# Encoder trunk: two small start loads issued by ScalarE, and the first norm's turned chunks handed over in pairs

## The edit

ScalarE's program issues the loads of the unit matrix and of g as its first two instructions; SyncE's no longer does. The turned chunks of the first norm are put elsewhere in PSUM: chunk c of tile t lies in bank 4 + c // 2, so that a bank holds one pair of chunks of both tiles, where it held four chunks of one tile. ScalarE and VectorE hand the chunks over pair by pair, on two new semaphores: pair 0 after unit 0, pair 1 after unit 1, pairs 2 and 3 after unit 2 (before: four chunks after unit 0, four after unit 1). TensorE waits for one pair for each unit, and turns the second tile only when all four pairs of the first are split. The count of the old semaphores falls by the first norm's share.

```diff
@@ sync
             sp.dma_start(h[:, 0, :], x[0, 0:P, :]).then_inc(x_in[0], 16)
-            sp.dma_start(cst[:, 0:P], consts[:, 0:P]).then_inc(ident_in, 16)
-            sp.dma_start(g_rows, norm_mix_g[0].rearrange("(c p) -> c p", p=P)).then_inc(g_in, 16)
@@
+        def first_turned(t, c):
+
+            return ps[:, 4 + c // 2, SEQ * t + P * (c % 2):SEQ * t + P * (c % 2) + P]
@@ scalar
-            def first_hi(t, b):
+            def first_loads():
+
+                act.dma_start(cst[:, 0:P], consts[:, 0:P]).then_inc(ident_in, 16)
+                act.dma_start(g_rows, norm_mix_g[0].rearrange("(c p) -> c p", p=P)).then_inc(g_in, 16)
+
+            def first_hi(t, pairs):
 
                 act.wait_ge(g_ok0, 1)
-                act.wait_ge(xt_ps, 2 * t + b + 1)
-                for c in range(4):
-                    ins = act.activation(xh[:, 4 * b + c, P * t:P * t + P], ps[:, 4 + 2 * t + b, P * c:P * c + P],
-                                         ACT.Copy, scale=g_col[:, 4 * b + c:4 * b + c + 1])
-                ins.then_inc(xh_ok, 1)
+                for r in pairs:
+                    act.wait_ge(xt_ps, 2 * t + r // 2 + 1)
+                    for c in (2 * r, 2 * r + 1):
+                        ins = act.activation(xh[:, c, P * t:P * t + P], first_turned(t, c), ACT.Copy,
+                                             scale=g_col[:, c:c + 1])
+                    ins.then_inc(first_h, 1)
@@
+                    first_loads()
                     norm_table(0)
                     norm(0, 0)
                     hi(B, 0)
-                    first_hi(0, 0)
+                    first_hi(0, range(1))
                     hi(B, 1)
-                    first_hi(0, 1)
+                    first_hi(0, range(1, 2))
                     hi(B, 2)
+                    first_hi(0, range(2, 4))
                     norm(0, 1)
                     hi(B, 3)
-                    for b in range(2):
-                        first_hi(1, b)
+                    first_hi(1, range(4))
@@ vector
-            def first_lo(t, b):
-
-                dve.wait_ge(xh_ok, 2 * t + b + 1)
-                for c in range(4):
-                    at = (slice(None), 4 * b + c, slice(P * t, P * t + P))
-                    ins = dve.scalar_tensor_tensor(out=xl[at], in0=ps[:, 4 + 2 * t + b, P * c:P * c + P],
-                                                   scalar=g_col[:, 4 * b + c:4 * b + c + 1], in1=xh[at].bitcast(F32),
-                                                   op0=ALU.mult, op1=ALU.subtract)
-                ins.then_inc(xl_ok, 1)
+            def first_lo(t, pairs):
+
+                for r in pairs:
+                    dve.wait_ge(first_h, 4 * t + r + 1)
+                    for c in (2 * r, 2 * r + 1):
+                        at = (slice(None), c, slice(P * t, P * t + P))
+                        ins = dve.scalar_tensor_tensor(out=xl[at], in0=first_turned(t, c), scalar=g_col[:, c:c + 1],
+                                                       in1=xh[at].bitcast(F32), op0=ALU.mult, op1=ALU.subtract)
+                    ins.then_inc(first_l, 1)
@@
                     lo(B, 0)
-                    first_lo(0, 0)
+                    first_lo(0, range(1))
                     lo(B, 1)
-                    first_lo(0, 1)
+                    first_lo(0, range(1, 2))
                     lo(B, 2)
+                    first_lo(0, range(2, 4))
                     norm(0, 1)
                     lo(B, 3)
-                    for b in range(2):
-                        first_lo(1, b)
+                    first_lo(1, range(4))
@@ tensor
                 for c in range(4):
-                    ins = pe.transpose(ps[:, 4 + 2 * t + b, P * c:P * c + P], hn[:, t, P * (4 * b + c):P * (4 * b + c) + P], ident)
+                    dst = ps[:, 4 + 2 * t + b, P * c:P * c + P] if n else first_turned(t, 4 * b + c)
+                    ins = pe.transpose(dst, hn[:, t, P * (4 * b + c):P * (4 * b + c) + P], ident)
                 ins.then_inc(xt_ps, 1)
 
             def first_tokens(n, base, bank):
 
+                def split_ready(t, r):
+
+                    if n == 0:
+                        pe.wait_ge(first_l, 4 * t + r + 1)
+                    else:
+                        pe.wait_ge(xl_ok, 4 * (n - 1) + 2 * t + r // 2 + 1)
+
                 for r in range(4):
-                    pe.wait_ge(xl_ok, 4 * n + r // 2 + 1)
+                    split_ready(0, r)
                     unit_tokens_tile(base, r, r, bank, 0)
                     if r == 2:
+                        if n == 0:
+                            pe.wait_ge(first_l, 4)
                         for b in range(2):
                             turn(n, 1, b)
                 for r in range(4):
-                    pe.wait_ge(xl_ok, 4 * n + 2 + r // 2 + 1)
+                    split_ready(1, r)
                     unit_tokens_tile(base, r, r, bank + 1, 1)
```

More of the change, by code:

```diff
@@ L232, in build @@
         g_in, g_turned, g_ok0 = sem("g_in"), sem("g_turned"), sem("g_ok0")
+        first_h, first_l = sem("first_h"), sem("first_l")
         ident_in, const_in, vec_in, rw_in = sem("ident_in"), sem("const_in"), sem("vec_in"), sem("rw_in")
@@ L899, in first_columns @@
                 dve.wait_ge(g_ok0, 1)
-            def first_lo(t, b):
-                dve.wait_ge(xh_ok, 2 * t + b + 1)
-                for c in range(4):
-                    at = (slice(None), 4 * b + c, slice(P * t, P * t + P))
-                    ins = dve.scalar_tensor_tensor(out=xl[at], in0=ps[:, 4 + 2 * t + b, P * c:P * c + P],
-                                                   scalar=g_col[:, 4 * b + c:4 * b + c + 1], in1=xh[at].bitcast(F32),
-                                                   op0=ALU.mult, op1=ALU.subtract)
-                ins.then_inc(xl_ok, 1)
+            def first_lo(t, pairs):
[6 more added lines that the diff above has]
+                    ins.then_inc(first_l, 1)
             def norm_lo(n, t, b):
-                dve.wait_ge(xh_ok, 4 * n + 2 * t + b + 1)
+                dve.wait_ge(xh_ok, 4 * (n - 1) + 2 * t + b + 1)
                 at = (slice(None), slice(4 * b, 4 * b + 4), slice(P * t, P * t + P))
@@ L1547, in mixer @@
                         pe.wait_ge(evac_d, evacs(DVE_EVACS, l, 0))
-                        pe.wait_ge(xl_ok, 8 * l + 4)
+                        if l:
+                            pe.wait_ge(xl_ok, 4 * (2 * l - 1) + 4)
+                        else:
+                            pe.wait_ge(first_l, 8)
                         for m in range(BC):
```

## The program it belongs to

```python
def rms_norm(x, g):
    xf = x.astype(jnp.float32)
    y = xf * lax.rsqrt(jnp.mean(xf * xf, axis=-1, keepdims=True) + RMS_EPS)
    return (y * g.astype(jnp.float32)).astype(x.dtype)

def hybrid_mixer(xn, ...):
    proj = xn @ w_in + b_in            # 1024 -> 6144
    ...                                # attention, Fourier, recurrent branch, gates
    return merged @ w_out

for l in range(DEPTH):                 # DEPTH = 2
    h = h + hybrid_mixer(rms_norm(h, norm_mix_g[l]), ...)
    xn = rms_norm(h, norm_ffn_g[l])
    h = h + (swiglu(xn, ...) if l % 2 == 0 else moe_swiglu(xn, ...))
return rms_norm(h, final_g)
```

## The kernel as it stood

| | |
|---|---|
| time, median of 3 runs | 1135.92 us (1135.53 to 1136.58) |
| profiled execution, its own time | 1134.26 us |
| its span | 1132.4 us |
| PE busy | 1108.6 us (98%) |
| DVE busy | 870.5 us (77%) |
| ACT busy | 721.1 us (64%) |
| granted TensorE clock, mean | 0.992 |

### Profiler output for the unedited kernel

One profiled execution on the slowest core, in us unless ns is written; L12 is line 12 of the kernel. 1 busy time (PEld: TensorE's weight loads), 2 busy tenths in 40 slices (PEclk: granted clock), 3 DMA queues, 4 the chain that ended last, 5 costly groups with the idle time before them and its releaser, 6 DMA issues.

```text
span 1132.4 us, 19283 instructions
## 1 busy us (share of the span) xinstructions
PE 1108.6 (98%) x6872; PEld 972.3 (86%) x6872; DVE 870.5 (77%) x1064; ACT 721.1 (64%) x978; POOL 52.5 (5%) x29
## 2 busy tenths in 40 slices
PE   7999999999999999999999999999999999999996
PEld 5989989979999997989989988888788888888884
DVE  5875885865553457666785767999999999999996
ACT  5467664464444445456765356888878788887874
POOL 0200000000000000200000000101010101001010
PEclk9999999999999999999999998999999999999998
DMA  9955445556555756845445569999999999999951
GB/s 284 252 170 163 133 147 189 178 169 209 186 164 172 220 186 170 242 150 183 133 131 187 167 219 371 360 395 340 373 354 360 373 341 386 337 391 335 389 216 40
DMA packets 139500, 276.47 MB, mean 244 GB/s; under 512 B 26608, under 2 KB 26928, under 8 KB 139440
## 3 DMA queue, kind: packets, MB, share of 16 engines
q1 hardware_dynamic: 137136, 267.26, 70.3%
q0 software_dynamic: 2304, 8.39, 2.1%
HBM read 273.52 MB, written 2.10 MB: 243 GB/s over the span
## 4 chain that ended last, share of the span: by engine, by line
PE 84%; DVE 8%; ACT 4%; issue 2%; DMA 2%; SPq 0%; DVEq 0%; ACTq 0%; POOLq 0%
PE ps L1423 26%; PE ps L1425 25%; PE ps L1424 25%; DVE w_lo L880 2%; PE ps L1578 1%; ACT w_hi L501 1%; PE ps L1731 1%; DMA gates<-hn_rows,slot_row 1%; DVE gates L892 1%; PE ps L1804 1%; DMA raw<-in_w_in_dram 1%; PE ps L1606 1%; PE ps L1552 1%; ACT p_t L675 1%; PE ps L1717 1%
## 5 line engine op out<-in xcount | busy, mean ns | idle before, releaser
L880 DVE TENSOR_TENSOR w_lo<-raw,w_hi 128x1024 fp32r<-128x1024 f32 x272 | 330.5, 1230 | 157.4 <-ACT w_hi L501 154.4
L501 ACT ACTIVATE w_hi<-raw 128x1024 fp32r<-128x1024 f32 x272 | 285.9, 1059 | 183.4 <-PE ps L1425 178.1
L1423 PE MATMUL ps<-xh,w_hi 128*128 128x256 f32 x960 | 274.5, 286 | 0.0
L1424 PE MATMUL ps<-xl,w_hi 128*128 128x256 f32 x960 | 271.6, 283 | 0.0
L1425 PE MATMUL ps<-xh,w_lo 128*128 128x256 f32 x960 | 271.6, 283 | 0.0
L1423 PEld LDWEIGHTS ps<-xh,w_hi 128*128 128x128 f32 x960 | 184.1, 192 | 2.6 <-issue 2.1
L1424 PEld LDWEIGHTS ps<-xl,w_hi 128*128 128x128 f32 x960 | 184.1, 192 | 0.4
L1425 PEld LDWEIGHTS ps<-xh,w_lo 128*128 128x128 f32 x960 | 184.0, 192 | 0.0
L1423 PE MATMUL ps<-w_hi,xh 128*128 128x512 f32 x448 | 178.1, 398 | 5.0 <-DVE w_lo L880 2.6
L1424 PE MATMUL ps<-w_lo,xh 128*128 128x512 f32 x448 | 174.8, 390 | 0.0
L1425 PE MATMUL ps<-w_hi,xl 128*128 128x512 f32 x448 | 174.7, 390 | 0.0
(11 more groups left out here) (229 smaller groups left out, 1561.5 us busy)
## 6 DMA issues: line engine op xcount, KB each, us to landing
mix<-in_moe_w_gu_dram SPq DMA_DIRECT2D x112, 512.0 KB, 7.4
raw<-in_w_in_dram SPq DMA_DIRECT2D x96, 512.0 KB, 4.2
raw<-in_moe_w_gu_dram SPq DMA_DIRECT2D x80, 512.0 KB, 5.6
mix<-in_moe_w_down_dram SPq DMA_DIRECT2D x80, 512.0 KB, 5.5
raw<-in_ffn_w_gu_dram SPq DMA_DIRECT2D x48, 512.0 KB, 4.3
raw<-in_w_branch_dram SPq DMA_DIRECT2D x24, 512.0 KB, 4.3
raw<-in_ffn_w_down_dram SPq DMA_DIRECT2D x24, 512.0 KB, 4.6
raw<-in_w_out_dram SPq DMA_DIRECT2D x16, 512.0 KB, 3.9
```

Of the source, the lines that this page charges most:

```text
L501: act.activation(halves(u)[0], src, ACT.Copy).then_inc(hi_done, 1)
L880: dve.tensor_tensor(w_l, place(u)[0], w_h.bitcast(F32), ALU.subtract).then_inc(lo_done, 1)
L1423: mm(dst, ah, bh, start=first, stop=False, skip_group_check=True)
L1424: mm(dst, ah, bl, start=False, stop=False, skip_group_check=True)
```

## Forecast, written ahead of the run

TensorE was taken as the bound, busy without a gap from 25 us, so only the start could move. Pairs 0.27 plus earlier arrival 0.4 made about 0.7 us less: 1135.2 us, range 1133.8 to 1136.5.

## Timing with the edit

Change in run time: -0.26%.

| | before | changed |
|---|---|---|
| time, median of 22 runs each | 1135.37 us | 1132.71 us |
| ratio, with its 95% interval | | 0.9974 [0.9965, 0.9982] |
| profiled execution, its own time | 1134.26 us | 1132.83 us |
| its span | 1132.4 us | 1131.0 us |
| PE busy | 1108.6 us | 1109.3 us |

The change makes the kernel faster by 0.26%. The two medians differ by 2.66 us, the spans of the two profiled executions by 1.4 us. One run of the kernel before (5922 us) and one of the kernel with 14 transposes (2226 us) among the experiments were disturbed and are left out of all ratios and means.

What follows compares the result with a forecast made beforehand.

Steps and rivals of the forecast that it cites:

- how much of the earlier issue reaches the arrival: Second weight unit at the start: weight loads issue 0.79 us sooner, of which an estimated 0.4 us (0 to 0.8) reaches its arrival.
- The pairs: Handover of turned chunks at the start: work reordered, none removed; second tile starts at about 19.4 instead of 19.67 us, 0.27 sooner.
- the 0.65 us wait that goes: TensorE ahead of the second tile: it then needs only one pair, ready by about 18.6 us, so this wait disappears.
- The delay that was forecast: VectorE before the second tile's norm: six chunks instead of four after the second unit's arrival, norm and fourth unit's low half 0.56 us later.
- the second unit's arrival: Start of the kernel: it stands behind TensorE's waits; ScalarE gets the second weight unit at 10.51 us after 0.74 us idle.
- only met the next wait: TensorE's first product at the start: coming earlier gains nothing, since the second unit ends the next wait.
- named as a danger: Start: small loads beside x's first tile delay it and the weights by more than the issues gave: 1136.6 us; slower had chance 0.04.

## Afterwards

### Why the prediction was wrong

The measured main cause: with the two small loads off SyncE's queue, the weights are issued 0.9 us sooner and the second weight unit, on which the start hangs, lands 1.6 us sooner in the profiled executions and about 2.5 us sooner on the mean of several. TensorE's run on the second token tile, behind which it is almost never idle (10.00 of 10.00 us busy from 25 to 35 us), starts 1.6 us sooner in the profiled executions. This was forecast in kind and mis-sized: a gain of 0.7 us was forecast, 0.4 of it from this, and the medians differ by 2.7. Half a microsecond of the miss in the time itself is the base: the forecast counted from a median of three runs, 1135.92 us, and that of 22 is 1135.37.

**The step that failed: how much of the earlier issue reaches the arrival.** The prediction took 0.4 us, between 0 and 0.79, arguing that the DMA engines were 0.79 busy at 2 to 5 us and that the bytes ahead stay the same. It took the issue time saved as the most that could be won (and added only the two issues' own times; from the first of them to the first weight issue, 1.21 to 2.10 us, it is 0.89). Eight traces, in us (a unit is taken when ScalarE begins it; "waited": after idle time for that load; the last column is what the DMA engines moved from 5 to 8 us; filler transposes are TensorE's work for nobody between the turned first tile and the first product, 5 of them in the kernel before and in the changed one):

```
                                 weight  first unit              second unit               second tile's  GB/s,
kernel                           issue   landed     taken        landed      taken         product        5 to 8 us
before                           2.10    7.66       7.68 waited  10.48       10.51 waited  19.67          322
pairs alone                      2.10    9.07       9.10 waited  11.68       11.71 waited  21.37 *        326
before, 14 filler transposes     2.10    8.58       8.61 waited  11.21       11.24 waited  20.38          325
before, no filler transposes     2.10    9.32       9.35 waited  11.95       11.97 waited  22.75 *        332
changed, two 4-byte loads ahead  1.85    7.85       7.87 waited  10.49       10.51 waited  19.26          285
loads alone                      1.20    6.13       6.15         8.77        9.43          18.69          394
changed                          1.20    6.25       6.27         8.88        9.34          18.10          400
changed, second time             1.20    6.19       6.21         8.91        8.94          17.69          379
* with 6.83 us at half clock around the first product
```

With the issue at 2.10 us the second unit landed at 10.48 to 11.95 us, mean of the four 11.33; with the issue at 1.20 at 8.77 to 8.91, mean 8.85: 2.5 us sooner on average, and steady where it was scattered. ScalarE made use of 2.1 us of that (taken at 11.36 and 9.24 on the mean), because it now takes the second unit only after the chunks that stand ahead of it. Two 4-byte loads put ahead of the weights, which moved the first issue from 1.20 to 1.85 us, were enough to bring the waits back and the second unit to 10.49 us. So the place in SyncE's order of issue is what counts, not the 68 KB. The share of 0.79 did mean that there was room, and more than the prediction gave it: in the changed kernel the same 3 us are 0.96 busy and move 305 instead of 266 GB/s, and the next 3 us, from 5 to 8, are 1.03 instead of 0.92 busy and move 400 instead of 322. By 8 us that is 0.35 MB more, an estimate of 0.9 us at 400 GB/s. All three traces with the issue at 1.20 us are that full from 5 to 8 us, none of the others is. Why the DMA engines stay fuller with the earlier issue, and why the second unit lands sooner still than these 0.9 us say, was not settled. The Trainium skill, in "Trainium Kernel Development and Optimization" (Key Constraints), says that DMAs from several engines' queues run on the same 16 DMA engines and that "issuing from several engines concurrently only saves the sequencer's issue time". The cause agrees with it; the size does not, since 0.9 us saved at SyncE brought the second unit 1.6 us sooner in the two profiled executions, and the measurement decides.

**One trace was taken for the typical one.** Three more traces of kernels with the same order of loads had the first unit 0.9 to 1.7 us later than the trace of before. The term of 0.4 us was thus bounded from the luckiest start of four, which hid about 0.85 us (11.36 less 10.51) of what the early issue saves. The term fails without that too: against this very trace the second unit landed 1.6 us sooner, twice the upper bound.

**The pairs.** Handing the turned chunks over in pairs was given 0.27 us: two more chunks ahead of the second tile's norm, against the 0.65 us wait that goes. From the start of the second unit to the second tile's first product the kernels with four-chunk groups took 9.16, 9.26 and 9.14 us, those with pairs 8.76, 8.75 and 8.75 (traces at full clock there). The pairs, with the new places in PSUM that they bring, are worth 0.4 us at the start: right in kind, somewhat small in size. The delay that was forecast came (VectorE ended the fourth unit's low half 0.52 us later after the second unit, 0.56 expected); the missing 0.13 us is that the second tile was let in only at the end of the product before it, while in the trace it starts 0.23 us after that product's start (17.87 and 18.10 us). With the pairs alone the time's ratio is 0.9995 [0.9976, 1.0014], with the loads alone 0.9985 [0.9972, 0.9998]; the runs resolve the loads' part and not the pairs'.

**What held.** In the kernel before the second unit's arrival was the release that mattered; the first product, 0.8 us sooner in the changed kernel's profile (10.30 against 11.09 us), only met the next wait; and the head start passed on almost unchanged, 1.60 us at 125 us and 1.66 us at 600 us, since TensorE is the bound. The small loads did delay the first tile of x, which was named as a danger: ScalarE took it at 4.88 instead of 4.57 us. That was small but perhaps not free. In the changed kernel ScalarE waits 1.50 us for the turned first tile and takes the second unit 0.46 us after it landed; in its second trace x was taken at 4.75 us, and the second unit 0.03 us after it landed.

**The sum.** The traces of the start give 1.57 us between the two profiled executions, and 2.1 us between the means of two each at full clock (19.67 and, with 14 transposes, 20.38 us; 18.10 and 17.69 changed). The runs whose clock is on record (57 of the kernel before, 34 of the changed one, partly on different chips) give 3.0 us between the means, 1135.31 against 1132.32. Executions with a mean clock of 0.995 or more, which leaves room for a half-clock stretch only at the very end, took 1131.07 us (mean of 7) against 1128.98 us (mean of 5), a difference of 2.1 us; those between 0.9895 and 0.995 differ by 2.5 us (33 runs and 28). Few runs stand behind the 2.1 us, and where both kernels were timed side by side it was 2.9 us (3 runs and 2). So 1.6 to 2.1 us are shown by the start, and the rest, up to about 1 us, stays open.

**The clock.** Part of the rest may be this. The changed kernel's runs had a mean clock of 0.9922, those of before 0.9909, and 1 of 34 against 17 of 57 were under 0.9895. Most executions hold a stretch at half clock, by the traces of 10 or 14 us near 680 to 690 us, right behind the experts' routing; one of 10.24 us cost 4.0 us. The one trace under 0.9895, of the kernel without filler transposes, holds a second one at the start, where TensorE idled 4.04 us for the late first unit. The 17 runs took 1136.94 us on the mean, 1.6 us more than the 33 between 0.9895 and 0.995, and so raise the mean of before by some 0.5 us, an estimate. That they too had a stretch at the start, which earlier weights would prevent, is not shown. Shortening TensorE's idle time there with 14 instead of 5 transposes left none of 11 runs under 0.9895, but the time at a ratio of 1.0005 [0.9992, 1.0018]; taking the transposes out left it at 0.9997 [0.9982, 1.0013]. Neither interval can resolve half a microsecond.

What was not tried: handing over pairs with the old places in PSUM. There VectorE could read one pair while ScalarE reads the other in the same bank, with no semaphore between them. So what the pairs gave was measured with the new places only.

### What to carry to other kernels

At a kernel's start, look at what stands ahead of the first large loads in the order of issue: here moving two small loads to another engine's queue brought the large ones forward by about twice the issue time that it saved. Size such a term from several executions, since one trace of a start may be 1 to 2 us early or late. And where the bound engine is busy without a gap from some point on, what is won ahead of that point arrives at the end nearly in full.

### What the runs showed of the hardware

- Loads issued at the same times by the same program landed very differently from one execution to the next: the first 512 KB unit, issued at 2.10 us, was taken up at 7.68, 8.61, 9.10 and 9.35 us. Issued at 1.20 us it was taken up at 6.15, 6.21 and 6.27 us.
- With the two small loads ahead of the weights in the same queue, the DMA engines moved 322 to 332 GB/s from 5 to 8 us in four traces; with them on the other queue 379 to 400 in three, and with two 4-byte loads in their place 285 in one.
- A load of 4 bytes ahead of large ones is not free: two of them (issues of 0.33 and 0.23 us) put the landing of the second unit from 8.88 back to 10.49 us.
- The granted clock fell to its lower level, 1.2 GHz of 2.4, during TensorE's idle waits of 2.99 and 4.04 us ahead of the first product, and stayed there for 6.83 us (granted clock 0.66 over 10 to 20 us). It cost about 0.9 and 1.5 us. In the traces with idle waits of 1.57 us and less there it did not fall.
- Half-clock stretches near 690 us were 10.24 or 13.65 us long in six traces and absent in two. Whether an execution gets one moves its time by some 4 to 5 us (4.0 between two traces, 4.8 between the runs of before with and without), more than the whole change.
